# Spacing the output projection from the mixing stage in a paced background, with an earlier shift of each tile and a smaller lead for the matrix engine

## The diff under test

The cost of the first output block of a segment is 8 more in the clock, and each first half of a `turn` costs 3, not 0.5. TensorE's limit after its i-th weighed row is (i + 2) parts of the job, not (i + 3); most jobs have 8 such rows. In VectorE's program an output block is multiplied at its own number, where all three were at the number of the last one; tile i - 1 is shifted ahead of the last block of tile i, not behind the sum of tile i. `shift_tile` no longer yields, since its callers place it.

```diff
@@ def chain_cost(key)
     if name == "out":
         a, b = OUT_COLS[key[3]]
-        return 8 * (b - a) / 600
+        return 8 * (b - a) / 600 + (8 if key[2:] == (0, 0) else 0)
+    if name == "turn" and key[3] == 0:
+        return 3
     return {"project": 3.4, "qkv": 5.1, ...}.get(name, 0.5)
@@ block.tensor
                 for i, r in enumerate(rows):
                     weigh(r)
-                    pace.up_to(limit(s, min(0.9, (i + 3) / len(rows))))
+                    pace.up_to(limit(s, min(0.9, (i + 2) / len(rows))))
@@ block.vector, background()
                     for i in range(size(g)):
                         yield from add_x(g, i)
-                        if i:
-                            yield from shift_tile(g, i - 1)
-                    yield from shift_tile(g, size(g) - 1)
+                    yield min(number["project", T0[g] * HEADS], number["turn", g, size(g) - 1, 0])
+                    shift_tile(g, size(g) - 1)
@@ def add_x(g, i)
-                yield number["out", g, i, len(OUT_COLS) - 1]
-                dve.wait_ge(rows_in, 48 * (g + 1 + (t > PS)) + 16 * (t == PS))
-                if t:
-                    dve.wait_ge(added, t)
                 for c, (a, e) in enumerate(OUT_COLS):
                     key = ("out", g, i, c)
+                    yield number[key]
+                    if c == 0:
+                        dve.wait_ge(rows_in, 48 * (g + 1 + (t > PS)) + 16 * (t == PS))
+                        if t:
+                            dve.wait_ge(added, t)
+                    if i and c == len(OUT_COLS) - 1:
+                        shift_tile(g, i - 1)
                     wait_filled(dve, key)
                     dve.tensor_tensor(y[0:R, a:e], bank(key)[0:R, 0:e - a], gate[0:R, a:e], ALU.mult).then_inc(out_of(key), 1)
@@ def shift_tile(g, i)
-                yield number["out", g, i + 1, 0] if i + 1 < size(g) else min(number["project", T0[g] * HEADS],
-                                                                                           number["turn", g, i, 0])
                 dve.wait_ge(rooted, t + 1)
```

## What the kernel has to compute

```python
def token_mix(h, ...):
    z = h @ w_in                       # q, k, v, conv inputs, two gates
    ...                                # attention and short convolution
    mix = jax.nn.sigmoid(ga) * (o_attn @ w_attn_o) + jax.nn.sigmoid(gc) * (zc @ w_conv_o)
    return mix @ w_o, ...

x = x + g1 * mo                        # mo = mix @ w_o: the "output stage"
h = rmsnorm(x, n2) * (1 + sc2) + sh2   # root, then "shift" of a tile
x = x + g2 * peer(h, ...)
# peer: q = h @ w_query; scores against sub_keys; top 16 of each half; top 16 pairs of 8 heads
#       act = <h, expert_u[idx]>; coef = softmax gate * gelu(act); out = sum coef * expert_v[idx]
y = rmsnorm(x, norm_f_g)
```

## Baseline

| quantity | value |
| --- | --- |
| median of 3 runs | 3985.01 us (3975.69 to 3988.59) |
| profiled execution, its own time | 3985.98 us |
| profiled execution, its span | 3984.1 us |
| PE busy | 3157.0 us (79%) |
| DVE (VectorE) busy | 2904.2 us (73%) |
| POOL (GpSimd) busy | 2244.6 us (56%) |
| ACT (ScalarE) busy | 672.7 us (17%) |
| DMA | 1456.72 MB, mean 366 GB/s |

### One profiled run, no edit

The page is one execution under the profiler, slowest core; times in us unless marked ns, Lnnn a source line. Parts: engine busy times, 40 slices in busy tenths (PEclk is TensorE's granted clock), DMA queues, the critical chain, the costliest instruction groups (busy, mean ns, idle before and its releaser), DMA issues.

```text
span 3984.1 us, 35760 instructions
## 1 busy us (share of the span) xinstructions
PE 3157.0 (79%) x10446; PEld 1811.8 (45%) x10446; DVE 2904.2 (73%) x6586; ACT 672.7 (17%) x1883; POOL 2244.6 (56%) x2189
## 2 busy tenths in 40 slices
PE   7788999899988897979897776588877765566666
PEld 3675667655544454654453343345444521122222
DVE  1235655677798776678798777668768888888897
ACT  1111121311022210321002221111111200100111
POOL 0012333556566664656666565456657677777775
PEclk9799989999988998989997788789988877788888
DMA  8799788999999998999999899999999999999998
GB/s 286 247 309 332 251 303 312 391 393 407 360 367 366 386 380 336 397 397 382 407 390 380 312 367 369 349 364 400 403 346 406 406 410 409 401 403 409 408 366 317
DMA packets 557275, 1456.72 MB, mean 366 GB/s; under 512 B 51585, under 2 KB 265473, under 8 KB 557057
## 3 DMA queue, kind: packets, MB, share of 16 engines
q0 software_dynamic: 313648, 1142.49, 74.1%
q1 hardware_dynamic: 203956, 267.83, 19.7%
q10 hardware_dynamic: 39480, 44.12, 3.2%
HBM read 1420.69 MB, written 33.57 MB: 365 GB/s over the span
## 4 chain that ended last, share of the span: by engine, by line
DMA 17%; PE 10%; POOL 10%; DVE 9%; issue 6%; ACT 1%; SPq 0%; ACTq 0%; DVEq 0%; POOLq 0%
DMA peer_vring<-in_expert_v,peer_idx 12%; POOL peer_uring L912 5%; POOL peer_vring L922 5%; PE peer_psA L1323 4%; DMA peer_uring<-in_expert_u,peer_idx 4%; DVE peer_uring L2123 2%; PE peer_psB L1236 2%; DVE peer_acc L2139 2%; PE peer_psB L1214 1%; DMA peer_w<-keys_turned 1%; PE peer_psB L1265 1%; PE peer_psB L1104 0%; DMA peer_w<-in_w_query 0%; DVE peer_mx L1917 0%; PE peer_psB L1166 0%
## 5 line engine op out<-in xcount | busy, mean ns | idle before, releaser
L922 POOL DMA_INDIRECT peer_vring<-in_expert_v,peer_idx x1088 | 1121.0, 1030 | 1049.9 <-PE peer_psA L1323 769.3
L1323 PE MATMUL peer_psA<-peer_vring,peer_diag 128*128 128x512 f32 x2336 | 1312.3, 701 | 486.2 <-DMA peer_vring<-in_expert_v,peer_idx 320.6
L2123 DVE CUSTOM_DVE_ANT_0 peer_uring<-peer_uring,peer_psH 128x1024 f32<-128x1024 f32 x1088 | 1318.3, 1212 | 311.6 <-DMA peer_uring<-in_expert_u,peer_idx 307.1
L912 POOL DMA_INDIRECT peer_uring<-in_expert_u,peer_idx x1088 | 1117.8, 1027 | 506.7 <-issue 294.7
L1323 PEld LDWEIGHTS peer_psA<-peer_vring,peer_diag 128*128 128x128 f32 x2336 | 482.5, 220 | 1138.2 <-issue 956.8
L2139 DVE SCALAR_TENSOR_TENSOR peer_acc<-peer_vring,peer_coef,peer_acc 128x1024 f32<-128x1024 f32 x495 | 636.2, 1285 | 88.0 <-DMA peer_vring<-in_expert_v,peer_idx 81.6
L1294 PE MATMUL peer_psB<-peer_w,peer_hT 128*128 128x256 f32 x1152 | 280.9, 400 | 41.7 <-DMA peer_w<-in_w_query 41.0
L1104 PE MATMUL peer_psB<-peer_w,peer_hT 128*128 128x384 f32 (+1 forms) x864 | 294.3, 496 | 1.6 <-ACT peer_hT L1438 0.9
L1214 PE MATMUL peer_psB<-peer_hT,peer_w 128*128 128x128 f32 (+3 forms) x1152 | 280.5, 404 | 11.8 <-DMA peer_w<-in_w_in 11.8
L1294 PEld LDWEIGHTS peer_psB<-peer_w,peer_hT 128*128 128x128 f32 x1152 | 232.4, 204 | 103.8 <-DMA peer_w<-in_w_query 45.4
L1214 PEld LDWEIGHTS peer_psB<-peer_hT,peer_w 128*128 128x128 f32 x1152 | 205.4, 201 | 95.9 <-issue 18.2
(11 more groups left out here) (216 smaller groups left out, 2722.3 us busy)
## 6 DMA issues: line engine op xcount, KB each, us to landing
peer_w<-in_w_in SPq DMA_DIRECT2D x64, 1536.0 KB, 15.0
peer_w<-in_w_query SPq DMA_DIRECT2D x32, 1024.0 KB, 17.0
peer_w<-in_w_ada SPq DMA_DIRECT2D x16, 1536.0 KB, 11.3
peer_uring<-in_expert_u,peer_idx POOLq DMA_INDIRECT x1088, 10.9
peer_vring<-in_expert_v,peer_idx POOLq DMA_INDIRECT x1088, 10.8
peer_w<-in_w_o SPq DMA_DIRECT2D x8, 1536.0 KB, 13.0
peer_w<-in_w_conv_o SPq DMA_DIRECT2D x8, 1152.0 KB, 8.7
peer_arena<-mod_rows SPq DMA_DIRECT2D x18, 512.0 KB
```

Source lines behind the costliest of these rows:

```text
L912: pool.indirect_dma_start(out=uring[:, r % U, :], out_offset=None, in_=io["expert_u"], in_offset=bass.IndirectOffsetOnAxis(ap=idx[:, s % 4 ...
L922: pool.indirect_dma_start(out=vring[:, r % V, :], out_offset=None, in_=io["expert_v"], in_offset=bass.IndirectOffsetOnAxis(ap=idx[:, s % 4 ...
L1323: last = pe.matmul(psA[:, c * 512:(c + 1) * 512], diag[:, a % DG, :], vring[:, r % V, c * 512:(c + 1) * 512], start=first, stop=False, ski ...
L2123: dve.tensor_tensor_reduce(uring[:, r % U, :], uring[:, r % U, :], psH[:], 1.0, 0.0, ALU.mult, ALU.add, act_[:, k:k + 1]).then_inc(u_used, 1)
```

## Measured

Faster: a run takes 1.1% less time than it did.

The changed kernel took 3936.07 us (median of 4 runs, 3930.59 to 3939.28) beside 3981.41 us for the kernel before (4 runs). The ratio is 0.9886, with a 95% interval of 0.9868 to 0.9903: 45 us faster, three times the forecast 15 us and outside the stated range of 3942 to 3998 us.

The account below looks back on a forecast made before the run. The prediction took the gathers, at about 403 GB/s, to bound the kernel outside the busiest background stretches. Of 26.7 us lost in output-stage dips it expected 15 back: 3985 - 15 = 3970 us, range 3942 to 3998 us.

Parts of the forecast that it names:

- Direction: Whole kernel: faster, 3985 to 3970 us; chance 0.52 of faster by over 0.3%, 0.28 within, 0.20 slower by over 0.3%.
- The gathers bind the kernel: Outside the busiest background stretches, gathers were said to bound the kernel, with the DMA engines moving about 403 GB/s.
- The term that was put at nothing: TensorE's smaller lead: weighed rows sooner behind background bursts, but mixing blocks less often ready for VectorE; no us given.
- the dips at two output stages: Third and fourth segments' output stages: rates of 234, 319 and 298 GB/s cost 26.7 us; 15 us expected back.
- The chain blamed for the dips: VectorE waits for gate rows (32.8 us), TensorE for shifted rows (23.0) and query weights (41.0); weighing stops, GpSimd issues no gathers.
- What is regained reaches the end: Time won at the output stages, 15 us, shortens the whole kernel, since the gathers behind are bandwidth-bound.
- The second segment gives nothing: Second segment runs with TensorE full, so the forecast gave it no gain.
- The strongest way to be slower: VectorE's waits for mixing blocks (111.1 us, 41 times) and like waits grow, 30 us reaching the gathers, nothing gained: 4015 us.

## Afterwards

### Why the prediction was wrong

The main cause of the 45 us is the one line that lowers TensorE's lead from three eighths of a job to two. With it alone the kernel took 3951.15 us beside 3983.30, 32 us faster (ratio 0.9918, interval 0.9902 to 0.9935), and with all the rest of the change but not it, 3985.20 us, no faster. The forecast put this line at nothing and took its 15 us from the output stages; in sum the parts aimed at these gave nothing by themselves.

- **Direction: right.** The kernel became faster, by 45 us where 15 was forecast; the time of 3936 us lies below the range of 3942 to 3998. That it came out faster is in part luck: the parts that were to bring the 15 us bring nothing without the smaller lead.
- **The gathers bind the kernel, and a full value ring stops GpSimd: right.** GpSimd's wait for TensorE's weighing was 769.3 us before and 707.7 after. In the kernel with the lead alone it was 32.4 us less than before for a gain of 32 us.
- **The term that was put at nothing: the smaller lead.** The forecast took the dips at two output stages (26.7 us) as the whole of what could be won; the lead, it said, cuts both ways, and it got no term. Before, the background allowed for three eighths of a job ran in one piece between a job's first and second weighed row; the gap there was 15.8 us on average, and GpSimd stood 360 us in all over 50 jobs ahead of the one gather per job that needs the second row's slot. With the lead of two alone these were 10.6 and 211 us; other gathers lost part of that again, and 39 us were left over. With TensorE's limit behind that first row kept at three eighths and the lead smaller elsewhere the kernel took 3971.53 us beside 3981.93: about 20 of the 32 us hang on that gap, 10 on the later rows.
- **Where the lead pays: measured, but not explained.** The gap shrank all over the background, but by the traces the lead alone won its time in jobs 8 to 23 (22 us) and 30 to 33 (16 us) and nothing in jobs 34 to 45. In jobs 30 to 33 TensorE was also granted more of its clock, 0.811 of full speed beside 0.745. With all of the change but the lead the same jobs had 0.775 and took 212 us, beside 211 before and 195 with the lead alone: the first 0.03 of the clock gave nothing there. No run parts the rest of it from the lead.
- **The chain blamed for the dips (gate rows, shifted rows, query weights): these waits do not follow the time.** They were 96.8 us before and 111.5 after. With the clock costs alone (8 more for a segment's first output block, 3 for the first half of a transpose) the wait for gate rows fell from 32.8 to 13.3 us, and the kernel took 3988.52 us beside 3983.30. With VectorE's new order alone the wait for shifted rows halved to 11.1 us, that for gate rows doubled to 61.9, and the kernel took 3980.99 us.
- **"What is regained reaches the end": wrong for the output stages.** With the clock costs alone the three stretches of jobs with an output stage took 34 us less than before (976 to 942 us), though 15 of these lie in jobs 16 to 23, where traces of kernels with the same costs differ by 20. But the three stretches between them took 44 us more (1190 to 1234 us). The pacing clock spreads a segment over a fixed number of jobs, and the forecast put what the output takes from the other stages at nothing. What is won by job 51, where the background ends, does reach the end: from there to job 70 the changed kernel stays 48 to 49 us ahead.
- **The second segment gives nothing, since TensorE is full there: wrong at the place, though with the lead of three nothing was kept.** By job 8, behind its output stage, the changed kernel is 19 us ahead, the kernel with all but the lead 17 us, and the kernel with the lead alone is not ahead at all. By job 16 the kernel with all but the lead is 2 us behind.
- **The strongest way to be slower (VectorE finds mixing blocks less often ready): real, but small.** That wait went from 111.1 to 118.3 us with the lead alone, and the kernel was 32 us faster.

The parts are not additive. Clock costs and VectorE's order together gave nothing with the lead of three (3985.20 beside 3983.30 us), but with the lead of two they make the difference between 3951.15 and 3936.07 us, some 13 to 15 us. By the traces, of these the full change is 10 us ahead of the lead alone at job 4 already, and 6 more come in jobs 30 to 33. In the stretches with an output stage it wins 29 us, and in those between them it loses 29. Single traces of kernels with the same clock costs differ by several microseconds in places, and by 20 us in jobs 16 to 23, so where these 13 to 15 us come from stays open.

The Trainium skill, page "PSUM — Partial Sum Buffer", section "Engine vs sequencer instructions", says that the matmuls of TensorE start and complete in program order and that GpSimd's queue is strictly first in, first out. The trace agrees: in job 16 of the kernel before, a weighed row stood behind 16.8 us of mixing matmuls, and GpSimd issued nothing for 13.27 us behind one value gather that waited for it.

The Trainium skill, page "Perfetto Trace Analysis", section "Optimization Strategy", says that a gap that repeats through a stretch can mean too little SBUF or PSUM for the next tile. Here the repeating gap was indeed a ring of eight that was full, but it shrank with no slot added, from 360 to 211 us over 50 jobs with the smaller lead alone, when the consumer came back to the ring sooner.

### What to carry to other kernels

When an engine that works in order serves a ring of buffers between pieces of other work, look at the longest piece between two visits to the ring, not at the average lead or at the waits that look odd: here a third less work in that one piece was worth about 20 of 3980 us. Ask of every pacing constant how often it acts: one that acts in every job can outweigh a visible dip in two stages, even if it pays in only some of the jobs. Where a pacing clock shares out a fixed time, ask which stages pay for what one of them is given: with its costs changed alone, 34 us won at the output stages were paid for with 44 us between them. Moving the long run behind the last row of the job only moved the stall (3977.74 us beside 3981.93); it had to be cut.

### What was not expected of the hardware

GpSimd's gathers themselves did not change (1031 ns for a value gather after, 1030 before): the whole difference lies in idle time ahead of them. Removing visible waits can leave the time where it was: with the clock costs alone, 19.5 us less waiting of VectorE for gate rows went with 5 us more in total. TensorE was granted a little more of its clock as the waits shrank, 0.891 of full speed on average in the changed kernel's profile and 0.875 in the one before; no run parts this from the change of order.
